# The branch projections of the first block's recurrence and attention outputs as three products of halves, with GpSimd making the halves of the weights and of the recurrence output

**Trace summary.** How to read it: one execution, slowest core, us unless ns; L and a number is a source line. 1 busy time by engine, 2 the same in 40 slices (tenths; PEclk the granted TensorE clock), 3 DMA queues, 4 the chain that set the end, 5 groups by cost and what they waited for, 6 DMA issues and landing times.

```text
span 2315.4 us, 38031 instructions
## 1 busy us (share of the span) xinstructions
PE 2187.4 (94%) x14438; PEld 1882.8 (81%) x14438; DVE 1506.9 (65%) x2368; ACT 1159.6 (50%) x1605; POOL 283.9 (12%) x187
## 2 busy tenths in 40 slices
PE   7999999999999999999999889999989988999997
PEld 6987667999898766899976678887879577888786
DVE  5856356655685446666533687888774258788876
ACT  4552542444464353345333266766654446676665
POOL 4743000110475200111000000000000000000000
PEclk9999899999999999999999889999999998999999
DMA  4531213555453122456532147988845414798884
GB/s 167 173 110 65 79 59 128 192 183 172 144 166 101 61 86 83 173 175 193 170 110 91 55 157 244 315 302 305 294 167 182 154 46 164 241 317 302 302 296 142
DMA packets 109957, 397.46 MB, mean 172 GB/s; under 512 B 12104, under 2 KB 14160, under 8 KB 109520
## 3 DMA queue, kind: packets, MB, share of 16 engines
q1 hardware_dynamic: 108720, 393.98, 50.7%
q10 hardware_dynamic: 1056, 1.06, 0.1%
HBM read 393.93 MB, written 1.06 MB: 171 GB/s over the span
## 4 chain that ended last, share of the span: by engine, by line
PE 80%; DVE 13%; ACT 4%; issue 1%; DMA 1%; POOL 0%; DVEq 0%; ACTq 0%; SPq 0%; POOLq 0%
PE psum L560 79%; DVE W_LO L1745 3%; DVE region L1750 1%; PE psum L568 1%; ACT W_HI L1264 1%; DVE region L1753 1%; DVE RS L1782 1%; ACT region L1269 1%; DVE SQ L1750 1%; ACT region L1273 1%; DMA ring<-in_weights 0%; DVE X_LO L1750 0%; ACT SQ L1269 0%; DMA PAR<-in_params 0%; ACT XT L1269 0%
## 5 line engine op out<-in xcount | busy, mean ns | idle before, releaser
L1264 ACT ACTIVATE W_HI<-ring 128x1024 fp32r<-128x1024 f32 x503 | 534.1, 1062 | 341.9 <-PE psum L560 250.9
L1745 DVE TENSOR_TENSOR W_LO<-ring,W_HI 128x1024 fp32r<-128x1024 f32 x435 | 533.1, 1225 | 229.5 <-ACT W_HI L1264 218.4
L560 PE MATMUL psum<-X_HI,W_HI 128*128 128x256 f32 x808 | 232.8, 288 | 8.4 <-DVE W_LO L1745 6.5
L560 PE MATMUL psum<-X_LO,W_HI 128*128 128x256 f32 x808 | 228.1, 282 | 0.0
L560 PE MATMUL psum<-X_HI,W_LO 128*128 128x256 f32 x808 | 227.9, 282 | 0.0
L1273 ACT ACTIVATE region<-psum 128x272 f32<-128x272 f32 (+10 forms) x223 | 89.0, 399 | 229.8 <-PE psum L560 207.0
L2501 POOL TENSOR_TENSOR W_LO<-ring,W_HI 128x1024 fp32r<-128x1024 f32 x68 | 163.6, 2406 | 146.5 <-ACT W_HI L1264 145.4
L1745 DVE TENSOR_TENSOR W_LO<-SQ,W_HI 128x1024 fp32r<-128x1024 f32 x128 | 156.9, 1226 | 36.7 <-ACT W_HI L1264 32.9
L560 PE MATMUL psum<-HN,ring 128*128 128x272 f32 (+1 forms) x640 | 164.6, 416 | 9.7 <-DVE HN L1757 9.7
L560 PE MATMUL psum<-HN_HI,W_HI 128*128 128x272 f32 (+1 forms) x544 | 160.9, 296 | 12.6 <-POOL W_LO L2501 12.6
L1264 ACT ACTIVATE W_HI<-SQ 128x1024 fp32r<-128x1024 f32 x128 | 136.0, 1062 | 69.6 <-PE psum L560 67.3
(11 more groups left out here) (340 smaller groups left out, 4956.8 us busy)
## 6 DMA issues: line engine op xcount, KB each, us to landing
ring<-in_weights SPq DMA_DIRECT2D x616, 512.0 KB, 4.3
SQ<-in_weights SPq DMA_DIRECT2D x128, 512.0 KB, 4.9
XT<-in_x SPq DMA_DIRECT2D x1, 1088.0 KB, 4.9
CST<-in_consts SPq DMA_DIRECT2D x1, 1082.5 KB, 7.1
SQ<-bias_by_distance ACTq DMA_DIRECT2D x1, 1024.0 KB, 5.2
out<-XT SPq DMA_DIRECT2D x8, 128.0 KB, 1.9
PAR<-in_params SPq DMA_DIRECT2D x1, 572.0 KB, 8.0
bias_by_distance<-MIX ACTq DMA_DIRECT2D x1, 12.0 KB
```

The costliest lines, as they stand in the source:

```text
L560: ins = nc.tensor.matmul(dst, w, x, start=start, stop=stop, skip_group_check=True)
L1264: lane(nc.scalar.activation(W_HI[:, s % SPLIT, :], ring_slot(n), ACT.Copy), split_hi)
L1745: lane(nc.vector.tensor_tensor(W_LO[:, s % SPLIT, :], ring_slot(n), W_HI[:, s % SPLIT, :].bitcast(F32), ALU.subtract), split_lo)
```

**Old kernel.**

| | us |
|---|---|
| median of 3 runs | 2321.34 |
| lowest, highest | 2315.6, 2321.52 |
| the profiled execution: its time | 2317.22 |
| the profiled execution: its span | 2315.4 |
| TensorE busy | 2187.4 (94%) |
| VectorE busy | 1506.9 (65%) |
| ScalarE busy | 1159.6 (50%) |
| GpSimd busy | 283.9 (12%) |
| mean granted clock of TensorE | 0.967 |

**Task.**

```python
for l in range(DEPTH):
    h = rms_norm(x, norm1_g[l])
    u = h @ w_in[l]
    ...
    y_a = conv_module(...)      # ends in h @ w_conv_out[l]
    y_b = mla(...)              # 8 heads of attention, ends in o @ w_attn_out[l]   (512 -> 1024)
    y_c = hgrn2(...)            # gated recurrence,     ends in o @ w_hgrn_out[l]   (512 -> 1024)
    gates = jax.nn.sigmoid(u_gate).reshape(B, L, N_BRANCH, D)
    mix = gates[:, :, 0] * y_a + gates[:, :, 1] * y_b + gates[:, :, 2] * y_c
    x = x + mix @ w_out[l]
    h2 = rms_norm(x, norm2_g[l])
    x = x + jnp.square(jax.nn.relu(h2 @ w_ff1[l])) @ w_ff2[l]
```

**Change tried.** The output projections of branches 1 and 2 now go on halves, in both layers: 16 chunks, 128 direct matmuls become 384 fp32r ones. The weights' low parts are made by GpSimd. The recurrence output is split by GpSimd in a new step function (four casts, four subtractions), once it is done and the queries are turned; the halves lie in RSQ's place. The attention output goes from PSUM straight to two halves: ScalarE copies the high part (in the place of the old copy), and a new step of VectorE, `attention_low`, subtracts it from PSUM and frees the bank. They lie in the first half of HN_HI and HN_LO.

```diff
@@ buffers
+        rsq = used[0]
         RSQ = at_region(HEADS, T)
+        with ExitStack() as heads:
+            sb("unused_heads", 4 * KT * T + 16 * 256 + rsq, stack=heads)
+            HO_HI, HO_LO = (sb(f"HO_{p}", 4, T, dtype=F32R, stack=heads) for p in ("HI", "LO"))
+        OT_HI, OT_LO = HN_HI[:, 0:4, :], low[:, 0:4, :]
@@ tensor engine
-                    w = chunk(isinstance(x(0), tuple))
+                    w = chunk(isinstance(x(0), tuple), by_pool=isinstance(x(0), tuple))
...
             def branch_out(l, b, c):
-                src, name = ((CO, "conv_done"), (HO, "hgrn_done"), (OT, None))[b]
-                ready = till(name, 4 * l) if name else lambda k: banks.await_read(pe, ("pv", l, k))
                 at = first_column(l)
-                half_projects(("branch", l, b), lambda k: src[:, k, at:T], T - at, (c,), None if c else ready)
+                if b == 0:
+                    x, ready = lambda k: CO[:, k, at:T], till("conv_done", 4 * l)
+                elif b == 1:
+                    x, ready = lambda k: (HO_HI[:, k, at:], HO_LO[:, k, at:]), till("hgrn_split", 4 * l)
+                else:
+                    x, ready = lambda k: (OT_HI[:, k, at:], OT_LO[:, k, at:]), lambda k: banks.await_read(pe, ("pv", l, k))
+                half_projects(("branch", l, b), x, T - at, (c,), None if c else ready)
@@ scalar engine
             def att_values(l, p):
-                evacuate(("pv", l, p), OT[:, p, :])
+                fn(OT_HI[:, p, :], wait_bank("pv", l, p)[:, :T], ACT.Copy, sem("pv_high"))
+                follow(("pv", l, p))
@@ vector engine
-                tt(QH[r, :, :], QH[r, :, :], RSQ[r, :, :], ALU.add)
+                tt(QH[r, :, :], QH[r, :, :], RSQ[r, :, :], ALU.add, sem("queries_turned"))
+
+            def attention_low(l, p):
+                dve.wait_ge(sem("pv_high"), 4 * l + p + 1)
+                src = wait_bank("pv", l, p)
+                free(nc.vector.tensor_tensor(OT_LO[:, p, :], src[:, :T], OT_HI[:, p, :].bitcast(F32), ALU.subtract), "pv", l, p)
@@ gpsimd engine
+            def turned_queries(l):
+                pool.wait_ge(sem("hgrn_done"), 4 * l + 4)
+                pool.wait_ge(sem("queries_turned"), l + 1)
+                for k in range(4):
+                    lane(nc.gpsimd.tensor_copy(HO_HI[:, k, :], HO[:, k, :T]))
+                    lane(nc.gpsimd.tensor_tensor(HO_LO[:, k, :], HO[:, k, :T], HO_HI[:, k, :].bitcast(F32), ALU.subtract), sem("hgrn_split"))
@@ schedule
+            s += [("attention_low", l, h // 2 - 1)] if h % 2 == 0 and h else []
...
-        s += [("branch_out", l, 2, c) for c in range(4)] + [("mix_out", l), ("norm", 2 * l + 1)]
+        s += [("attention_low", l, 3)] + [("branch_out", l, 2, c) for c in range(4)] + [("mix_out", l), ("norm", 2 * l + 1)]
```

**After the run.** Run time went up by 0.85%.

The changed kernel takes 2337.1 us in the median of 5 runs (2333.87 to 2342.06), the kernel before 2321.3 in 5 runs beside it. The ratio is 1.0085, with a 95% interval of 1.0066 to 1.0103: slower, and 2 us from the forecast of 2335. The profiled execution took 2337.74 us, its span is 2336.0 against 2315.4.

A forecast was written before the change was run, and what follows sets the result against it. TensorE was taken as busiest, but its edge with VectorE as already tight in both stages. Layers 6.3 + 6.3 and clock 3.0 gave 15.6 us: 2332.8 profiled, 2336.9 on the median; forecast 2335, range 2320 to 2345.

The forecast's parts named there:

- The mechanism: Attention and branch 2: GpSimd's eight weight splits per layer, 2.41 us each, hold VectorE's tensor-scalars and two-SBUF-input operations; PSUM-input ones pass.
- The rule: VectorE in a two-port mode and GpSimd contend for one port pair; whoever is first holds it for its whole instruction.
- the signs named: Tensor-scalars of 2 us and more, TensorE waits of 1 to 3 us, first MIX + GATE 2.4 us, no W_HI wait in branch 2.
- Head 0 to 1: Up to head 1's transpose: two GpSimd splits in a row delay its normalization; 2.8 us later.
- Head 1 to 3: Chunk 0.9 us shorter, but the subtraction on SM waits about 1.4 us and attention_low adds 0.46; net about 1.0 us later.
- Head 3 to 5: A split catches two of three tensor-scalars of head 4's normalization, and attention_low adds 0.46; 1.7 us later.
- Head 5 to 7: The same catch at head 6's normalization, 1.45 us, plus 0.46 for attention_low; 1.9 us later.
- The clock: TensorE's clock falls after longer waits: one loss before layer 0's mix_out, one in the attention; 3.0 us, ends 0 and 9.
- The rival in which the clock falls in most pairs: Three more clock losses a layer at 1.5 us, as the gaps come once per pair; 2344 us, chance 0.14.
- Branch 2: VectorE is the bound at 1.77 us an output; a split catches the first MIX + GATE; 0.2 us earlier.
- from head 7 to the last MIX: Up to branch 2 the shorter chunk is gained in full, 0.9 us earlier; branch 2 itself 0.2 us earlier.
- GpSimd's cast: Split of the recurrence output: the cast, not in the trace, changes nothing between 0.3 and 0.64 us.

The follow-up runs named there:

- The extra subtractions: Kernel before, with eight GpSimd subtractions of 128x1024 per layer added whose results nobody reads; ratio 1.0077.
- the zeros: Changed kernel, with GpSimd writing zeros as the branch chunks' low parts instead of subtracting; ratio 1.0008.
- the run with fitted waits: Changed kernel, with 5, 1, 2, 1, 2, 4 and 2 useless matmuls before the transposes of heads 1 to 7, filling TensorE's waits; ratio 1.0039.
- the run with pieces: Changed kernel, with each GpSimd branch subtraction cut into four of 256 columns; ratio 1.0053.
- the run with late low parts: Kernel before, with VectorE's splits of mix_out's chunks held back in branch 2, one at output 6, the next after the last; ratio 0.9974.
- the run by itself: Kernel before, with only VectorE's attention_low added, its result unread and the projections direct; ratio 1.0031.

**Why the prediction was right, and where it was not.**

The forecast was slower, by holds of VectorE beside GpSimd's splits, and that is what happened: 2335 against 2337.1, inside the range. Point by point:

**The mechanism** held as told. The rule was read from four rows of the kernel before: a long tensor-scalar, a two-input operation that ends with GpSimd's, and one with a PSUM input that passes. All three kinds act so in the changed kernel (2.83, 2.11 and 0.44 us). The extra subtractions show it without the halves, the zeros show the halves without it. Of the signs named, tensor-scalars of 2 us, TensorE's waits and the first MIX + GATE of branch 2 (2.13 us) are there. An operation already under way is not held by a subtraction that starts later: in the run with fitted waits the first tensor-scalar of head 6's normalization starts at 338.77, 0.11 us ahead of the W_LO, and keeps its 0.29 us; the second, behind it, takes 2.32.

**The steps of the attention** are best read from the run with fitted waits, where the clock is out of it, though its added matmuls are in it. Head 0 to 1: 2.1 us later in layer 0, 2.0 in layer 1 (the changed kernel itself 2.5 and 3.0, also at a clock of 1.00; predicted 2.8). Head 1 to 3: 1.1 and 1.3 (predicted 1.0). Head 3 to 5: 1.2 and 1.6 (predicted 1.7). Head 5 to 7: 1.8 and 1.9 (predicted 1.9). Predicted sum 7.4, measured 6.2 and 6.8. The size for heads 1 to 3 came out partly by other means in layer 0: the product on SM was held there for 0.2 us and not for 1.4, and TensorE's added matmuls end half a us behind head 3's normalization. The operations caught in the changed kernel are others than those I named, though: after head 1 I had the product on SM, and it was head 2's normalization (317.60, 2.64 us); after head 3 I had head 4's normalization, and it was MIX + GATE (329.81, 2.11 us). The run with fitted waits, at full clock, has the named ones behind head 3. There the timeline of GpSimd and VectorE reads:

```profile
326.65 2.34 POOL L2518 TENSOR_TENSOR W_LO<-ring,W_HI 128x1024 fp32r<-128x1024 f32 x1 [7.58 <-ACT W_HI L1275]
326.98 2.87 DVE L1765 TENSOR_SCALAR region<-region,SM 128x128 f32<-128x128 f32 x3
...
338.88 2.38 POOL L2518 TENSOR_TENSOR W_LO<-ring,W_HI 128x1024 fp32r<-128x1024 f32 x1 [9.89 <-ACT W_HI L1275]
338.77 3.03 DVE L1765 TENSOR_SCALAR region<-region,SM 128x128 f32<-128x128 f32 x3
```

Those are the normalizations of heads 4 and 6, as predicted. So the misses in place there fit the clock: TensorE's slow stretches shift VectorE's row against GpSimd's splits. Each operation met costs about the rest of a GpSimd instruction, which is why the sizes survive another name.

**The clock** is the step that failed. The prediction counted "one such loss there in layer 0, and one more somewhere in the attention: 3.0 us". The fitted waits put it at about 6 us in the two attentions alone (6.4 as read, with the reservations made there), and behind `mix_out`'s waits the same shows once more (windows of the kernel before, then of the changed one):

```profile
366.50:373.50 7.00, 6.85 (x53) 6.77 (x54) 4.03 (x7) 1.06 (x1) 0.00 (x0) 1.00 0.66 232
```

```profile
377.00:384.00 7.00, 6.99 (x33) 6.76 (x34) 1.72 (x5) 1.06 (x1) 0.00 (x0) 0.59 0.57 202
```

From the last MIX of layer 0 to head 0 of layer 1 the changed kernel loses another 2.8 us, where I had 1.5; 7.00 us at 0.59 instead of 1.00 are as much. The rival in which the clock falls in most pairs, given 0.14, described this correctly: it did fall in every pair, though in the last one of layer 1 only at its end, where it cost nothing (10.34 us with the waits filled and without). Its time, 2344, came out too late: it had 9 + 3 = 12 us for the clock, of which about 9 were lost, and the profiled execution regained 2.7 us elsewhere (below). The argument against it, that the share of work in a pair stays near 85%, was true and decided nothing: TensorE was busy for 11.19 of 13.00 us and 11.27 of 13.16, and the clock fell in both. Which waits bring it down these runs don't settle. In the changed kernel it fell behind one of 1.22 us; in the run with pieces it stayed at 1.00 behind 1.16 and 1.22.

**Branch 2** was read rightly as VectorE's (an output each 1.77 us; its first MIX + GATE held for 2.13 us; no wait for a W_HI there any more), and the run with late low parts used just that. The gain from the shorter chunks was not all there: from head 7 to the last MIX the changed kernel wins 0.7 us in layer 0 and 0.1 in layer 1, where I had 1.1 in each. Of the difference between the layers the rows show one part: in the 5 us behind head 7's transposes the granted clock is 0.66 in layer 0 and 0.50 in layer 1 of the changed kernel, where both layers of the kernel before have 0.66. The prediction's sum for branch 2 also lacks a term in its list: 4.5, six times 1.77, 0.95 and three times 1.26 are 19.9 us and not 20.6; the cast and FN_LO of the first output, 0.8 us, make up the difference.

**What cancelled.** By size, predicted against measured in the profiled execution: the attentions without clock 14.8 against 20.9 - 6.4 = 14.5; the clock 3.0 against 6.4 + 2.8 = 9.2 (the 6.4 with the same reservations); what head 7 to the last MIX gives -2.2 against -0.8. That would be 22.9; with 0.4 more ahead of the first head and 2.7 us less in the later part of the program, where the kernels are alike, it is the span's 20.6. The sum of the prediction was 15.6, 5 us too small. The forecast is close partly since the profiled execution regained those 2.7 us, and since 2335 stood between the sum on the profiled execution (2332.8) and the sum on the median (2336.9). The sign and the cause come from the working; that only 2 us are left is in part chance.

**`attention_low`** at 0.46 us ahead of three transposes was right (0.48, 0.47 and 0.66 in the run by itself). **GpSimd's cast** is 0.41 us, between the bounds given, and costs nothing.

**What to carry to other kernels.**

Before moving work to an idle engine, ask whom it shares something with. GpSimd was at 0 us in these stretches, nobody waited long for it, and its subtraction of 2.4 us still cost more than TensorE's 13 us could give, since it held VectorE's short operations on the path to TensorE. A trace that already has both engines at work somewhere shows the rule, in the maximum beside the median of a group.

A wait of 1 to 3 us on TensorE can cost more than its length: in the changed kernel the matmuls behind such waits ran at the lower clock, in every pair, and that was about three tenths of the loss in the attention (6.4 of 20.9 us). A sum of waits should carry this once for each wait, with its own upper bound, and not once for the program.

Where the chain leaves the main engine, the cheapest microseconds are those in the other engine's row: taking one split, and the wait for weights ahead of another, out of VectorE's row before the last MIX won 0.26%, while the faster matmuls of the whole change won nothing.

**What the runs showed of the hardware beyond what was expected.**

- A small operation is held as long as a big one: a product of three columns waited 2.24 us (0.16 by itself) for a GpSimd subtraction.
- A GpSimd memset (0.95 us for 128x1024) holds a tensor-scalar (1.14 us instead of 0.28) and leaves an operation with two SBUF inputs alone (0.44 us, begun while the memset runs).
- Four GpSimd subtractions of 256 columns cost GpSimd more than one of 1024 (eight took 6.38 us at head 1, two whole ones 4.78). Whether the kernel loses less by them isn't settled: 1.0053 against 1.0085, with intervals that overlap.
- TensorE's clock stayed at 1.00 when its waits were filled with useless fp32 matmuls, and the changed kernel gained 0.46% (1.0085 to 1.0039) by work that it throws away.
